# Decoder layer with a routed mixture of experts: routing each tile of tokens while the next tile is mixed

**Profile.** How to read it: one execution, slowest core, us unless ns; L and a number is a source line. 1 busy time by engine, 2 the same in 40 slices (tenths; PEclk the granted TensorE clock), 3 DMA queues, 4 the chain that set the end, 5 groups by cost and what they waited for, 6 DMA issues and landing times. The chain is left out here.

```text
span 1230.9 us, 15623 instructions
## 1 busy us (share of the span) xinstructions
PE 1057.8 (86%) x5141; PEld 869.0 (71%) x5141; DVE 851.2 (69%) x1068; ACT 745.2 (61%) x963; POOL 164.8 (13%) x176
## 2 busy tenths in 40 slices
PE   4999999996778699962799999999999999999800
PEld 3788776775556588852588888888888888888700
DVE  6301555316788753436699999999999999999746
ACT  6211655525677722220688888888888888888624
POOL 1000000000000000011014211221122122111115
PEclk7899999998899799975799999999999999999955
DMA  7121111000003273345488999999999999998564
GB/s 231 35 68 35 35 45 57 1 3 3 1 1 140 57 273 137 137 153 229 164 349 353 399 396 382 375 389 393 380 369 391 383 374 383 402 386 324 210 247 190
DMA packets 48484, 273.23 MB, mean 222 GB/s; under 512 B 10977, under 2 KB 21377, under 8 KB 36161
## 3 DMA queue, kind: packets, MB, share of 16 engines
q1 hardware_dynamic: 39104, 255.72, 52.9%
q0 software_dynamic: 9344, 17.06, 3.7%
HBM read 255.97 MB, written 33.55 MB: 235 GB/s over the span
## 5 line engine op out<-in xcount | busy, mean ns | idle before, releaser
L1293 DVE TENSOR_TENSOR w_lo<-qkvT,w_hi 128x1024 fp32r<-128x1024 f32 x192 | 223.6, 1213 | 4.6 <-ACT w_hi L1289 2.1
L1289 ACT ACTIVATE w_hi<-qkvT 128x1024 fp32r<-128x1024 f32 x192 | 192.6, 1057 | 36.8 <-PEq L1043 22.8
L65 PE MATMUL ps_gu<-w_hi,x_hi 128*128 128x512 f32 x512 | 163.1, 400 | 5.9 <-DVE x_lo L1337 4.7
L67 PE MATMUL ps_gu<-w_lo,x_hi 128*128 128x512 f32 x512 | 160.0, 394 | 0.0
L69 PE MATMUL ps_gu<-w_hi,x_lo 128*128 128x512 f32 x512 | 159.3, 393 | 0.0
L1293 DVE TENSOR_TENSOR w_lo<-gate_up,w_hi 128x1024 fp32r<-128x1024 f32 x128 | 148.0, 1211 | 2.1 <-ACT w_hi L1289 0.2
L1289 ACT ACTIVATE w_hi<-gate_up 128x1024 fp32r<-128x1024 f32 x128 | 126.4, 1057 | 4.9 <-PE ps_gu L69 4.9
L65 PEld LDWEIGHTS ps_gu<-w_hi,x_hi 128*128 128x128 f32 x512 | 94.8, 191 | 24.8 <-DVE x_lo L1337 5.4
L67 PEld LDWEIGHTS ps_gu<-w_lo,x_hi 128*128 128x128 f32 x512 | 97.2, 190 | 21.1
L69 PEld LDWEIGHTS ps_gu<-w_hi,x_lo 128*128 128x128 f32 x512 | 97.0, 189 | 21.2
L65 PE MATMUL ps_proj<-hT_hi,k_parts 128*128 128x512 f32 x320 | 101.2, 398 | 0.0
(11 more groups left out here) (239 smaller groups left out, 1757.0 us busy)
## 6 DMA issues: line engine op xcount, KB each, us to landing
qkvT<-in_w_exp_gate SPq DMA_DIRECT2D x16, 2048.0 KB, 10.4
qkvT<-in_w_exp_up SPq DMA_DIRECT2D x16, 2048.0 KB, 15.2
qkvT<-in_w_exp_down SPq DMA_DIRECT2D x16, 2048.0 KB, 14.9
gate_up<-in_w_exp_gate SPq DMA_DIRECT2D x16, 2048.0 KB, 10.7
gate_up<-in_w_exp_up SPq DMA_DIRECT2D x16, 2048.0 KB, 15.5
down<-in_w_exp_down SPq DMA_DIRECT2D x16, 2048.0 KB, 14.3
w_raw<-in_w_in SPq DMA_DIRECT2D x10, 1024.0 KB, 5.1
hn_d<-qkvT SPq DMA_DIRECT2D x16, 512.0 KB, 3.4
```

The lines of the kernel that those rows point to most:

```text
L65: nc_mm(o, lh, rh[h], start=start, stop=False)
L67: nc_mm(o, lh, rl[h], start=False, stop=False)
L1289: act.activation(two(w_hi, r), raw_unit(u, par), ACT.Copy).then_inc(q.split_high, 1)
L1293: dve.tensor_tensor(two(w_lo, r), raw_unit(u, par), two(w_hi, r).bitcast(F32), ALU.subtract).then_inc(q.split_low, 1)
```

**Old kernel.**

- median of three executions: 1232.92 us (1232.82 to 1233.58)
- the profiled execution: 1232.71 us, its span 1230.9 us
- mean granted TensorE clock: 0.927 of full speed
- TensorE busy: 1057.8 us (86%)
- VectorE busy: 851.2 us (69%)
- ScalarE busy: 745.2 us (61%)
- GpSimd busy: 164.8 us (13%)

**Computes.**

```
def hier_moe(xn, w_rg, b_rg, w_re, b_re, w_g, w_u, w_d):        # S=1024 tokens, D=1024, 4 groups x 8 experts
    lg = xf @ w_rg + b_rg                                       # (1024, 4)
    pg = jax.nn.softmax(lg, axis=-1)
    g_sel = jnp.argmax(lg, axis=-1)
    le = (xf @ w_re + b_re).reshape(t, N_GROUPS, EXPERTS_PER_GROUP)
    le_sel = jnp.take_along_axis(le, g_sel[:, None, None], axis=1)[:, 0]
    top_v, top_i = lax.top_k(le_sel, TOP_K)                     # top 2 inside the group
    gates = pg_sel[:, None] * jax.nn.softmax(top_v, axis=-1)
    eid = (g_sel[:, None] * EXPERTS_PER_GROUP + top_i).reshape(-1)
    ...
    def run_chunk(args):                                        # 128 slots of one expert
        ct, cg, e = args
        xc = xpad[ct]
        hdn = jax.nn.silu(xc @ w_g[e]) * (xc @ w_u[e])          # (1024 x 512), twice
        return (hdn @ w_d[e]) * cg[:, None]                     # (512 x 1024)
    ...

def reference(...):
    hn = rms_norm(x, mix_norm_w)
    q, k, v, xr, gr = jnp.split(hn @ w_in, splits, axis=-1)
    att = diff_attention(q, k, v, lam)                          # 4 heads of 128, causal, ALiBi
    att = rms_norm(att, head_norm_w, HEAD_NORM_EPS) * (1.0 - lambda_init)
    rnn = rglru_branch(xr, gr, ...)
    x = x + jnp.concatenate([att, rnn], axis=-1) @ w_out        # "mixing": 1024 x 1024 x 1024
    hn = rms_norm(x, ffn_norm_w)
    x = x + hier_moe(hn, w_router_group, b_router_group, w_router_expert, b_router_expert,
                     w_exp_gate, w_exp_up, w_exp_down)
    return rms_norm(x, final_norm_w)
```

**Change tried.**

- The blocks for mixing, routing and experts become one block, with the buffers placed by hand so that they can follow each other without a block's end.
- Routing goes tile by tile. While TensorE mixes tile n, VectorE chooses the experts of tile n-1 (`choose`), finds their places (`locate`) and adds them to the table (`enter`); TensorE does the small products for it (`rank`, `gather_entries`) between its mixing products.
- The router works on the raw sum: the rows of x2 are transposed before their norm (`turn_x2`), the router's weights are multiplied by the norm's weights once, and the root of each row scales the logits afterwards. The transposes of tile n stand directly behind its own mixing products.
- Chunks over 32 are placed by a separate computation (`overflow`, `overflow_products`, `overflow_entries`), which stands behind the first transposes of fetched rows on TensorE.
- VectorE splits three units of the first expert's weights ahead (`AHEAD`), between the last steps of routing.
- GpSimd's setting up of the routing tables moves to the head of the block.
- In `combine`, VectorE does the last scaling by root and weight in one operation with its result in `y_sb`; ScalarE's scaling and GpSimd's product, with its two output buffers, are gone.

The diff, cut to its core ("..." marks what is left out; the removed functions are those printed above):

```diff
+def mix_and_route(nc, io, persist, ctx):
+    mixT, ident, head_ss, head_w = (persist[n] for n in ("mixT", "ident", "head_ss", "head_w"))
...
+        sp.dma_start(w_rt[:, :, 0:NG], io["w_router_group"][0].rearrange("(k p) n -> p k n", p=P)).then_inc(small_in, 16)
+        sp.dma_start(w_rt[:, :, NG:], io["w_router_expert"][0].rearrange("(k p) n -> p k n", p=P)).then_inc(small_in, 16)
+        sp.dma_start(norm_t[:, :], io["ffn_norm_w"][0].rearrange("(k p) -> p k", p=P), allow_slow_non_contiguous=True).then_inc(small_in, 16)
+        sp.dma_start(norm_w[:, :], io["ffn_norm_w"][0].partition_broadcast(P)).then_inc(small_in, 16)
+        sp.dma_start(b_rt[:, 0:NG], io["b_router_group"][0].partition_broadcast(P)).then_inc(small_in, 16)
+        sp.dma_start(b_rt[:, NG:], io["b_router_expert"][0].partition_broadcast(P)).then_inc(small_in, 16)
...
+        sp.wait_ge(wout_split, KT)
+        load_gate_up(sp, io, persist, m, 0, 0)
+        for n in TILES:
+            if n + 2 < TT:
+                load_x(n + 2)
+            if n == TT - 1:
+                sp.wait_ge(c_split, TT)
+                load_gate_up(sp, io, persist, m, 1, 1)
+            sp.wait_ge(x2_ready, n + 1)
+            sp.dma_start(x2_d[n * P:(n + 1) * P, :], x2_sb[:, n % 2]).then_inc(x2_out[n % 2], 16)
+            sp.wait_ge(hn_ready, n + 1)
+            for copy in range(2):
+                sp.dma_start(hn_d[copy, n * P:(n + 1) * P, :], hn_sb[:, n % 2]).then_inc(hn_out[n % 2], 16)
+        for par in range(2):
+            sp.wait_ge(hn_out[par], 16 * TT)
+        sp.wait_ge(x2T_ready, TT)
+        sp.wait_ge(routed, TT)
+        load_down(sp, io, persist, m, 0, 0)
+        sp.wait_ge(y_done, TT)
+        sp.wait_ge(m.x_in[0], 16)
+        load_down(sp, io, persist, m, 1, 1)
...
+        pool.memset(persist["x5_sb"][:, :, :], 0.0).then_inc(set_up, 1)
+        pool.wait_ge(set_up, 12)
+        pool.affine_select(out=earlier[:, :], in_=ones[:, :], compare_op=ALU.is_gt, fill=0.0, base=0,
+                           pattern=[[1, P]], channel_multiplier=-1).then_inc(set_up, 1)
...
+        for n in TILES:
+            if n:
+                turned(n - 1)
+            if n + 1 < TT:
+                c_parts(n + 1)
+            norm(n)
+        turned(TT - 1)
+    def gate_parts(act):
+        act.wait_ge(exp_asked, 1)
+        act.activation(gexp[:, :, :], gexp[:, :, :], ACT.Exp).then_inc(exp_given, 1)
+        act.activation(diff[:, 1, :], diff[:, 0, :], ACT.Exp).then_inc(exp_given, 1)
...
+        def residual(n):
+            dve.wait_ge(y_done, n + 1)
+            dve.wait_ge(x_in[n % 2], n // 2 * 16 + 16)
+            need(dve, x2_out[n % 2], n // 2 * 16)
+            need(dve, x2_turned, n - 1)
+            dve.tensor_tensor(x2_sb[:, n % 2], ps_y[n % 2][:, :, :].rearrange("p a n -> p (a n)"), x_sb[:, n % 2],
+                              ALU.add).then_inc(x2_ready, 1)
...
+        def first_max(value, number, where, index, largest, one_hot):
+            link(dve.tensor_reduce(largest, value, AX.X, ALU.max))
+            link(dve.scalar_tensor_tensor(out=where, in0=value, scalar=largest, in1=number, op0=ALU.is_equal, op1=ALU.mult))
+            link(dve.tensor_reduce(index, where, AX.X, ALU.min))
+            link(dve.tensor_scalar(one_hot, number, index, None, ALU.is_equal))
+        def choose(n):
+            dve.wait_ge(routed, n + 1)
+            link(dve.scalar_tensor_tensor(out=lg[:, n], in0=ps_r[:, AT_LOGITS:AT_LOGITS + NG + NE],
+                                          scalar=stat[:, 2, n:n + 1], in1=b_rt[:, :], op0=ALU.mult, op1=ALU.add))
+            dve.sem_inc(logits_read, 1)
+            first_max(lg[:, n, 0:NG], iota_g[:, :], gcand[:, :], gidx[:, :], gmax[:, n:n + 1], gcand[:, :])
+            link(dve.tensor_scalar(gcand[:, :], gcand[:, :], -1.0, BIG, ALU.add, ALU.mult))
+            link(dve.tensor_tensor(masked[:, :].rearrange("p (g e) -> p g e", g=NG),
+                                   lg[:, n, NG:].rearrange("p (g e) -> p g e", g=NG),
+                                   gcand[:, :].unsqueeze(2).to_broadcast([P, NG, EPG]), ALU.add))
+            first_max(masked[:, :], iota_e[:, :], cand[:, :], idx[:, :], top[:, 0, n:n + 1], hot[:, 0, n])
+            link(dve.scalar_tensor_tensor(out=masked[:, :], in0=hot[:, 0, n], scalar=-BIG, in1=masked[:, :],
+                                          op0=ALU.mult, op1=ALU.add))
+            first_max(masked[:, :], iota_e[:, :], cand[:, :], idx[:, :], top[:, 1, n:n + 1], hot[:, 1, n])
+            need(dve, counted, n)
+            dve.tensor_tensor(both[:, :], hot[:, 0, n], hot[:, 1, n], ALU.add).then_inc(chosen, 1)
+        def locate(n):
+            need(dve, found_sums, n)
+            for w in range(2):
+                dve.tensor_scalar(chunk_has[:, w], hot[:, w, n], entry[:, w, n:n + 1], None, ALU.mult)
+            dve.wait_ge(counted, n + 1)
+            for w in range(2):
+                link(dve.tensor_tensor_reduce(cand[:, :], ps_r[:, AT_POS:AT_POS + NE], hot[:, w, n], 1.0, 0.0,
+                                              ALU.mult, ALU.add, place[:, w, n:n + 1]))
+            for w in range(2):
+                dve.tensor_scalar(at_place[:, w], iota_p[:, :], place[:, w, n:n + 1], None,
+                                  ALU.is_equal).then_inc(placed, 1)
+            link(dve.tensor_tensor(cum[:, :], cum[:, :], both[:, :], ALU.add))
+        def enter(n):
+            dve.wait_ge(found_sums, n + 1)
+            link(dve.tensor_tensor(found[:, :], found[:, :], ps_r[:, AT_ENTRY:AT_ENTRY + NE], ALU.add))
+            if n < TT - 1:
+                dve.sem_inc(entered, 1)
+                return
+            link(dve.tensor_scalar(empty[:, :], found[:, :], 0.0, 4.0 * SEQ, ALU.is_equal, ALU.mult))
+            dve.scalar_tensor_tensor(out=entries[:, 0:NE], in0=found[:, :], scalar=-1.0, in1=empty[:, :],
+                                     op0=ALU.add, op1=ALU.add).then_inc(entered, 1)
...
+        dve.wait_ge(small_in, 96)
+        for k in range(KT):
+            ins = dve.tensor_scalar(w_rt[:, k], w_rt[:, k], norm_t[:, k:k + 1], None, ALU.mult)
+        ins.then_inc(w_rt_ready, 1)
+        dve.wait_ge(set_up, 13)
+        for n in TILES:
+            if n + 1 < TT:
+                c_rest(n + 1)
+            if n:
+                choose(n - 1)
+                locate(n - 1)
+            residual(n)
+            if n + 2 < TT:
+                heads(n + 2)
+            if n:
+                enter(n - 1)
+            normed(n)
+        persist["split_ahead"](dve, range(0, 2))
+        choose(TT - 1)
+        locate(TT - 1)
+        dve.sem_inc(chosen, 1)
+        enter(TT - 1)
+        persist["split_ahead"](dve, range(2, 3))
+        overflow(dve, link)
+    def overflow(dve, link):
+        dve.tensor_tensor(gexp[:, :, :], lg[:, :, 0:NG], gmax[:, :].unsqueeze(2).to_broadcast([P, TT, NG]), ALU.subtract)
+        link(dve.tensor_tensor(diff[:, 0, :], top[:, 1, :], top[:, 0, :], ALU.subtract))
+        dve.sem_inc(exp_asked, 1)
+        dve.wait_ge(counted, TT + 1)
+        link(dve.tensor_copy(count[:, :], ps_r[:, AT_POS:AT_POS + NE]))
+        link(dve.tensor_tensor(over[:, :, :], count[:, :].unsqueeze(2).to_broadcast([P, NE, TT - 1]), limit[:, :, :], ALU.is_gt))
+        link(dve.tensor_reduce(more[:, :], over[:, :, :], AX.X, ALU.add))
...
+        dve.wait_ge(x2_ready, TT)
+        dve.tensor_tensor(at_extra[:, :, :], iota_p[:, :].unsqueeze(1).to_broadcast([P, 2 * TT, P]),
+                          slot_f[:, 0, :].unsqueeze(2).to_broadcast([P, 2 * TT, P]), ALU.is_equal).then_inc(placed, 1)
+    def overflow_entries(dve):
+        link = Link(dve, dve_late)
+        link(dve.tensor_tensor(before[:, :, :], upto[:, :].unsqueeze(1).to_broadcast([P, NX, NE]),
+                               iota_x[:, :].unsqueeze(2).to_broadcast([P, NX, NE]), ALU.is_le))
...
+        def turn_x2(n):
+            pe.wait_ge(x2_ready, n + 1)
+            need(pe, x2T_ready, n)
+            for k in range(KT):
+                mm = pe.transpose(ps_h[:, k // 4, (k % 4) * P:(k % 4 + 1) * P], x2_sb[:, n % 2, k * P:(k + 1) * P], ident[:, :])
+            mm.then_inc(x2_turned, 1)
+        def router(n):
+            pe.wait_ge(x2T_ready, n + 1)
+            if n == 0:
+                pe.wait_ge(w_rt_ready, 1)
+            need(pe, logits_read, n)
+            need(pe, entered, n)
+            for k in range(KT):
+                mm = pe.matmul(ps_r[:, AT_LOGITS:AT_LOGITS + NG + NE], x2T[:, n % 2, k], w_rt[:, k], start=k == 0, stop=k == KT - 1)
+            mm.then_inc(routed, 1)
+        def rank(n):
+            pe.wait_ge(chosen, n + 1)
+            pe.matmul(ps_r[:, AT_POS:AT_POS + NE], ones[:, :], cum[:, :], start=True, stop=False)
+            pe.matmul(ps_r[:, AT_POS:AT_POS + NE], earlier[:, :], both[:, :], start=False, stop=True).then_inc(counted, 1)
+        def gather_entries(n):
+            for w in range(2):
+                pe.wait_ge(placed, 2 * n + w + 1)
```

(250 more changed lines are left out.)

848 lines of the change are left out of this document (361 added, 487 removed).

**After the run.** The kernel needs nearly the same time, 0.17% less.

The changed kernel takes 1230.32 us (median of 20 executions, 1228.20 to 1232.78) against 1232.57 us for the kernel before (median of 20): a ratio of 0.9983, 95% interval 0.9976 to 0.9989. By the ratio that is about 2.1 us faster (1.4 to 3.0), where the forecast of 1236 us lies 3.4 us above the kernel before. The profiled execution took 1229.23 us, with a span of 1227.2 us.

A forecast was written before the change was run, and what follows sets the result against it. Mixing and the experts were taken as TensorE-bound, with a chain of small operations between them. The terms 20 + 1.5 - 15 - 6.5 summed to 0; 3 us for granted clock gave 1236 us, range 1219 to 1255.

The forecast's parts named there:

- an allowance of 3 us for TensorE's clock: TensorE's new pauses of about 1.5 us in every tile of mixing may cost granted clock; 3 us added as a mean.
- mixing: Seven tiles between the residual adds: a tile grows from 13.63 to 16.5 us, +20 us over seven.
- the tables set up ahead: Head of the block: tables set up before the first transposes cost +1.5 us.
- the way to the first expert product: From the last residual add to the first expert product: about 40 us instead of 55.3, -15 us.
- the last sum: End of the kernel: without GpSimd's products, at 4.1 us a tile, VectorE ends near 1221 instead of 1227.4, -6.5 us.
- the add: In each tile of mixing, TensorE's transposes of x2 wait for the 1.23 us add plus hand-overs, about 1.5 us.
- the choosing: In each tile of mixing, 17 dependent operations, near 3.8 us with hand-overs; ranking products wait about 0.8 us more.
- the ranks' and entries' products: In each tile of mixing, the small products for routing add 0.6 us on TensorE.
- The course named as the strongest the other way: In mixing, choosing hides fully under the products, a tile grows by only 1.5 us, and the time is 1223 us.
- the tile before: Mixing before the change: seven tiles between the residual adds at 439.73 and 535.13, so 13.63 us a tile.
- the overflow's placing and its 16 products: Behind the last add: about 8 us of placing and 16 products like those that took 7.06 us, before the first expert product.

**Why the prediction was wrong.**

**The main cause of the measured outcome.** The change is three large terms that nearly cancel: mixing got 23.6 us longer, the way from the last residual add to the first expert product 16.8 us shorter, and the last sum 8.0 us shorter, by the two traces. Runs confirm the split: the kernel before with only the new last sum took 1223.62 us against 1232.62 (8.8 us faster by the ratio of the runs), and the changed kernel with the old last sum took 1239.27 us (7.5 us slower than the kernel before by the ratio). The 2.1 us by which the whole change is faster are the last sum's gain less the loss of the routing tile by tile.

**The step that failed: an allowance of 3 us for TensorE's clock.** The terms of the prediction summed to 0, and only this allowance made the forecast slower: it took it that TensorE's new pauses in every tile might lower the granted clock. They didn't, and without the allowance the forecast would have been the time of the kernel before. This is the window of the changed kernel's mixing (columns as above: busy time by engine, then the granted clock):

```profile
437.00:560.00 123.00, 109.06 (x596) 91.23 (x594) 73.61 (x249) 25.12 (x44) 0.00 (x0) 1.00 0.47 174
```

TensorE stood still for 14 of the 123 us, in pieces of about 1 us, and the granted clock was 1.00, which is 2.4 GHz. The evidence used for the allowance was this stretch at the end of mixing before, with a granted clock of 0.83:

```profile
530.00:545.00 15.00, 11.03 (x58) 9.44 (x57) 3.62 (x5) 3.38 (x5) 0.00 (x0) 0.83 0.26 105
```

TensorE stood still there for 2.86 us in one piece, and for 1.11 us in a second. The sign of a sum that was 0 hung on a term that no row had shown in such a place. That the sum itself came near is in part luck: its four terms missed by +3.6 us (mixing), -1.2 (the tables set up ahead), -1.8 (the way to the first expert product) and -1.5 (the last sum), which leaves -0.9; the timed runs have -2.1, and -1.4 to -3.0 by their interval.

**Mixing, forecast at +20 us, took +23.6.** The mechanism was right: the transposes stand behind their own tile's products and wait for the add, the ranks wait for the choosing, and small products are new. The waits view of the changed kernel's mixing has both (us in all, times, longest):

```profile
PE ps_moe L1130 <- DVE x_sb L963: 8.4, 8, 1.3
PE ps_moe L1145 <- DVE both L997: 4.7, 6, 0.8
```

Per tile, from where the products could have gone on, it is 1.18 us for the add (1.5 forecast), 0.93 us for the choosing (0.8) and 0.83 us for the ranks' and entries' products (0.6), together 2.9 as forecast. The course named as the strongest the other way, with the choosing hidden under the products and 1223 us, fell with that wait for the ranks. The choosing took 4.1 us, where 3.8 was forecast. What was mis-sized was the start: the tile before was taken as 95.4 us through 7, or 13.63 us, but the first of these seven tiles, which has no router's products in it, took only 11.4 us (adds at 439.73 and 451.12). After the change these products, 1.7 us, stand in all seven. A tile with everything in it took 14.0 us before and 17.2 after, by VectorE's residual adds, first of the kernel before and then of the changed one:

```profile
493.52 1.23 DVE L913 TENSOR_TENSOR x_sb<-ps_y,x_sb 128x1024 f32<-128x1024 f32 x1 [5.03 <-PE ps_y L69]
...
521.50 1.23 DVE L913 TENSOR_TENSOR x_sb<-ps_y,x_sb 128x1024 f32<-128x1024 f32 x1 [4.79 <-PE ps_y L69]
```

```profile
506.44 1.23 DVE L963 TENSOR_TENSOR x_sb<-ps_moe,x_sb 128x1024 f32<-128x1024 f32 x1 [0.47 <-DVE cum L1010]
...
523.60 1.23 DVE L963 TENSOR_TENSOR x_sb<-ps_moe,x_sb 128x1024 f32<-128x1024 f32 x1 [0.48 <-DVE cum L1010]
```

Two tiles of the kernel before lie between the first two rows, and one of the changed kernel between the other two. With the transposes put six products later, a tile fell to 16.0 us and the kernel to 1221.75 us, 8.3 us under the changed kernel: this one placement cost 1.2 us in each of 7 tiles.

**The tables set up ahead, forecast at +1.5 us, took +0.3.** From ScalarE's table load to the first residual add it is 23.2 us before and 23.5 after. GpSimd's tables held the first transposes up by about 0.6 us. Half of that came back behind them, where the first pairs of mixing's products (about 0.85 us each at the lower clock, 0.46 after it) left the lower clock one pair sooner.

**The way to the first expert product, forecast at -15 us, gave -16.8.** The prediction said that what is left holds the overflow's placing and its 16 products in front of the first expert product, and the traces show both: VectorE's placing from 580.52 to 588.38 and the products of 7.01 us. This is the row of VectorE that starts the placing, and it stood idle before:

```profile
580.52 0.19 DVE L1060 COPY count<-ps_moe 128x32 f32<-128x32 f32 x1 [7.46 <-PE ps_moe L1178]
```

The 7.46 us are the fetch of the first rows, in which the placing could have run. With the product that the placing waits for put ahead of the transposes of the fetched rows, the kernel took 1224.59 us, 5.9 us less. The prediction counted this chain but didn't say that its order was what put it on the path. Its size was off by 1.8 us: 38.5 us were left, and not 40.

**The last sum, forecast at -6.5 us, gave -8.0 in the traces, and -8.8 in the timed runs with this part alone.** The mechanism was right: a gated sum of VectorE takes 1.28 us alone and 3.25 us when GpSimd's product runs beside it. These are rows of the kernel before:

```profile
1193.94 1.28 DVE L1646 SCALAR_TENSOR_TENSOR gate_up<-y,gates,gate_up 128x1024 f32<-128x1024 f32 x1
1194.06 1.13 ACT L1668 ACTIVATE gate_up<-gate_up,stat 128x1024 f32<-128x1024 f32 x1
...
1216.15 2.87 POOL L1631 TENSOR_TENSOR o<-gate_up,final_w 128x1024 f32<-128x1024 f32 x1 [0.42 <-ACT gate_up L1668]
1216.85 3.24 DVE L1646 SCALAR_TENSOR_TENSOR gate_up<-y,gates,gate_up 128x1024 f32<-128x1024 f32 x1
```

Beside ScalarE's scaling (L1668) a gated sum still took 1.28 us, so it is GpSimd's product that slows it. From the first gated sum's start to the last one's end it is 35.3 us before and 31.5 after, and from there to the end of the last product 7.3 us before and 3.0 after. So 3.7 us of the gain come from undisturbed sums, though VectorE also makes the products now, and 4.3 us from the shorter tail behind them. With only the output buffers freed, and GpSimd's product and ScalarE's scaling kept, the kernel took 1231.69 us against 1232.91, no difference by its interval, and the sums stayed at 2.0 us on average; so the gain is not from the buffers. The end was put about 1.5 us too late, because each tile of the new sum took 3.91 us and not 4.1. In the one trace of the changed kernel with the old last sum, that sum took 40.7 us and not 42.5, so the traces leave its gain uncertain by about 2 us.

The Trainium skill's page "SBUF — State Buffer", section "Who interferes with whom", states that a VectorE instruction with two inputs in SBUF contends with a GpSimd instruction that reads SBUF. The traces agree: both engines read SBUF there, and taking GpSimd away brought every sum back to 1.28 us.

**What to carry to other kernels.**

Before routing or any small chain is laid under products, write down TensorE's order and ask at each new item what it waits for: an item that needs its own tile's result, moved six products later, was worth 8.3 us here, and a count ahead of a fetch instead of behind it 5.9 us; the two weren't tried together. Where a change has several parts, time the smallest one alone, since here it held more than the whole gain. When VectorE and GpSimd both work on tensors in SBUF, compare VectorE's duration with and without the other, as giving VectorE the work of both can be faster: here it was, by 8.8 us.

**What the runs showed of the hardware.**

TensorE's granted clock stayed at 1.00 through seven tiles of the changed kernel with two idle pieces of about 0.8 and 1.0 us in each 17.2 us. Behind the last tile, in the same kernel, idle pieces of 1.01 and 1.33 us with only eight transposes between them were followed by a lower clock, during the small products of the router. These are TensorE's rows and the window of 560 to 562 us:

```profile
558.07 1.09 PE L1130 MATMUL ps_moe<-ident,x_sb 128*128 128x128 f32 x8 [1.01 <-DVE x_sb L963]
560.49 2.70 PE L1140 MATMUL ps_moe<-w_rt,qkvT 128*128 128x36 f32 x16 [1.33 <-ACT qkvT L912]
```

```profile
560.00:562.00 2.00, 1.51 (x12) 1.52 (x12) 2.00 (x2) 2.00 (x3) 0.00 (x0) 0.89 0.54 217
```

The same router's products take 1.87 us within mixing. Behind the same two idle pieces they took 1.98, 2.71 and 3.36 us in three other kernels, so the fall came at a different moment in each of these executions. A lower clock did follow pauses of TensorE, then, but behind mixing and not in its tiles.

In front of the second expert the clock fell behind an idle piece of 2.37 us: it was 1.00 until 612.50, and 0.50, which is 1.2 GHz, before the next idle piece, of 0.97 us, began. Pairs of matmuls then came every 0.85 us instead of 0.45. These are TensorE's rows and two windows:

```profile
611.49 0.73 PE L65 MATMUL ps_moe<-w_hi,x_hi 128*128 128x512 f32 x2 [2.37 <-DVE x_lo L1536]
...
614.35 1.22 PE L65 MATMUL ps_moe<-w_hi,x_hi 128*128 128x512 f32 x2 [0.97 <-DVE w_lo L1492]
615.37 1.06 PE L67 MATMUL ps_moe<-w_lo,x_hi 128*128 128x512 f32 x2
```

```profile
612.50:613.00 0.50, 0.50 (x3) 0.19 (x1) 0.50 (x1) 0.50 (x2) 0.00 (x0) 0.74 0.99 426
613.00:613.40 0.40, 0.38 (x1) 0.00 (x0) 0.40 (x2) 0.40 (x2) 0.00 (x0) 0.50 1.05 451
```

What makes the difference between these places wasn't tried.
